# Reordering the seams between the sublayers of a two-layer transformer kernel

## What was changed

Five things change at each seam:

- The two entry banks hold even and odd blocks instead of (0, 1, 4, 5) and (2, 3, 6, 7). VectorE scales odd blocks (1, 3 for tile 0; 1, 3, 5, 7 for tile 1) and ScalarE the others, instead of whole quarters.
- Normalising is two passes of 512 strided elements, even blocks (`n_even`) and then odd blocks (`n_ready`), instead of one of 1024.
- In an ffn's entry of tile 1 TensorE transposes ahead of the last block of unit 0's `up`, and half of unit 1's `up` stands ahead of turn 0; ScalarE and VectorE do the entry before silu(0) and hidden(0).
- VectorE's hidden(1) goes before the w_lo of slot 4.
- In the seams from the hybrid and the ffn before another ffn or mla, one low half (`entry_lo` 2) moves behind `gated(s, 1)` and one (`entry_lo` 3) between the variance and the normalising.

```diff
@@ -206,6 +206,7 @@
         dve_step = sem("dve_step")
         var_ready = sem("var_ready")
         rstd_ready = sem("rstd_ready")
+        n_even = sem("n_even")
         n_ready = sem("n_ready")
         n_tr = sem("n_tr")
         hf_act = sem("hf_act")
@@ -470,17 +471,23 @@
 
             return Y[t] if subs[s][0] == "ffn" else (G[t], T[t])
 
-        ENTRY_ACT = ((0, 2, 3), (0, 2))
-        ENTRY_DVE = ((1,), (1, 3))
-
-        def entry_count(quarters, s, t):
-
-            return 4 + (s - 1) * (len(quarters[0]) + len(quarters[1])) + t * len(quarters[0])
+        ENTRY_DVE = ((1, 3), (1, 3, 5, 7))
+
+        def entry_act(s, t, q):
+
+            return 4 + (s - 1) * 8 + t * 4 + q + 1
+
+        def entry_dve(s, t, n):
+
+            return 4 + (s - 1) * 6 + t * 2 + n + 1
 
         def turned(k):
 
-            n = k // 4 * 2 + k % 2
-            return slice(n * P, (n + 1) * P)
+            return slice(k // 2 * P, (k // 2 + 1) * P)
+
+        def even_odd(ap, v):
+
+            return ap.rearrange("p (n v c) -> p v n c", v=2, c=P)[:, v]
 
 
         block = ctx.enter_context(nc.Block())
@@ -774,20 +781,18 @@
                 if t == 0:
                     act.wait_ge(mods_ready, s)
                 act.wait_ge(h_ready, 4 * u)
-                own, other = entry_count(ENTRY_ACT, s, t), entry_count(ENTRY_DVE, s, t)
                 for q in range(4):
-                    if q in ENTRY_ACT[t]:
-                        if q == 3:
+                    for k in (2 * q, 2 * q + 1):
+                        if k in ENTRY_DVE[t]:
+                            continue
+                        if k == 5:
                             act.wait_ge(n_tr, 2 * u + 2)
-                        for k in (2 * q, 2 * q + 1):
-                            mm = nc.scalar.activation(scratch[:, k * P:(k + 1) * P], entry_banks(s, t)[q % 2][:, turned(k)],
-                                                      ACT.Identity, bias=mod_B[:, s, k:k + 1], scale=mod_G[:, s, k:k + 1])
-                        mm.then_inc(hf_act, 1)
-                        own += 1
-                        act.wait_ge(hf_act, own)
-                    else:
-                        other += 1
-                        act.wait_ge(hf_dve, other)
+                        mm = nc.scalar.activation(scratch[:, k * P:(k + 1) * P], entry_banks(s, t)[k % 2][:, turned(k)],
+                                                  ACT.Identity, bias=mod_B[:, s, k:k + 1], scale=mod_G[:, s, k:k + 1])
+                    mm.then_inc(hf_act, 1)
+                    act.wait_ge(hf_act, entry_act(s, t, q))
+                    if 2 * q + 1 in ENTRY_DVE[t]:
+                        act.wait_ge(hf_dve, entry_dve(s, t, q))
                     nc.scalar.activation(hT_hi[:, 2 * q:2 * q + 2, t * P:(t + 1) * P],
                                          scratch[:, q * 256:q * 256 + 256].rearrange("p (k n) -> p k n", k=2), ACT.Copy)\
                         .then_inc(h_hi_ready, 1)
@@ -842,11 +847,11 @@
                         nc.scalar.activation(fT_hi[:, i % 2, :], T[i % 2][:, 0:CW], ACT.Copy).then_inc(fT_hi_ready, 1)
 
                     for i in range(LAST + 1):
+                        if i == 0 and s > 0:
+                            enter(s, 1)
                         silu(i)
                         if s == 0 and i == 0:
                             split_hi(2)
-                        if i == 0 and s > 0:
-                            enter(s, 1)
                         if s == 0 and i == 1:
                             split_hi(4)
                         for n in mid_slots(i):
@@ -1062,14 +1067,13 @@
                 dve.wait_ge(h_ready, 4 * u)
                 if t == 0:
                     dve.wait_ge(mods_ready, s)
-                quarter_blocks(s, t, 1)
-
-            def quarter_blocks(s, t, q):
-
-                for k in (2 * q, 2 * q + 1):
-                    op = nc.vector.tensor_scalar(scratch[:, k * P:(k + 1) * P], entry_banks(s, t)[1][:, turned(k)],
-                                                 mod_G[:, s, k:k + 1], mod_B[:, s, k:k + 1], ALU.mult, ALU.add)
-                op.then_inc(hf_dve, 1)
+                for k in ENTRY_DVE[t][:2]:
+                    entry_block(s, t, k)
+
+            def entry_block(s, t, k):
+
+                nc.vector.tensor_scalar(scratch[:, k * P:(k + 1) * P], entry_banks(s, t)[1][:, turned(k)],
+                                        mod_G[:, s, k:k + 1], mod_B[:, s, k:k + 1], ALU.mult, ALU.add).then_inc(hf_dve, 1)
 
             def entry_lo(s, t, q):
 
@@ -1082,31 +1086,57 @@
             def enter(s, t):
 
                 entry_blocks(s, t)
-                entry_lo(s, t, 0)
-                quarter_blocks(s, t, 3)
-                for q in range(1, 4):
+                for q in range(4):
                     entry_lo(s, t, q)
+                    if t == 1 and q < 2:
+                        entry_block(s, t, 2 * q + 5)
 
             def seam(s):
 
                 entry_blocks(s + 1, 0)
+                early = early_third(s + 1)
                 if subs[s][0] == "mla":
                     for q in range(4):
                         entry_lo(s + 1, 0, q)
-                    gated(s, 0)
-                    added(s, 0)
-                    gated(s, 1)
                 else:
                     entry_lo(s + 1, 0, 0)
-                    gated(s, 0)
+                gated(s, 0)
+                if subs[s][0] != "mla":
                     entry_lo(s + 1, 0, 1)
-                    added(s, 0)
+                added(s, 0)
+                first = step.n
+                if early:
                     entry_lo(s + 1, 0, 2)
-                    gated(s, 1)
+                gated(s, 1)
+                if early:
                     entry_lo(s + 1, 0, 3)
-                    if early_third(s + 1):
-                        split_lo(base[s + 1] + 2)
+                    split_lo(base[s + 1] + 2)
+                elif subs[s][0] != "mla":
+                    entry_lo(s + 1, 0, 2)
                 added(s, 1)
+                dve.wait_ge(dve_step, first)
+                stats_of(1, 0)
+                dve.wait_ge(dve_step, step.n - 1)
+                stats_of(1, 1)
+                variance()
+                if subs[s][0] != "mla" and not early:
+                    entry_lo(s + 1, 0, 3)
+                normalize(s, 1)
+
+            def variance():
+
+                step.wait()
+                step(nc.vector.bn_aggr(mean_var[:, :], stats[:, :, :]))
+                step.wait()
+                nc.vector.tensor_scalar(var_eps[:, :], mean_var[:, 1:2], LN_EPS, None, ALU.add).then_inc(var_ready, 1)
+
+            def normalize(s, t):
+
+                dve.wait_ge(rstd_ready, 2 * s + t + 1)
+                for v in range(2):
+                    own = even_odd(x[:, t, :], v)
+                    nc.vector.tensor_scalar(own, own, mean_var[:, 0:1], rstd[:, 0:1], ALU.subtract, ALU.mult)\
+                        .then_inc((n_even, n_ready)[v], 1)
 
             def of_pieces(tile, s, first, count, each=1):
 
@@ -1225,10 +1255,7 @@
                     c = slice(half * 512, half * 512 + 512)
                     dve.wait_ge(dve_step, step.n - 1)
                     step(nc.vector.bn_stats(stats[:, half, :], x[:, t, c]))
-                step.wait()
-                step(nc.vector.bn_aggr(mean_var[:, :], stats[:, :, :]))
-                step.wait()
-                nc.vector.tensor_scalar(var_eps[:, :], mean_var[:, 1:2], LN_EPS, None, ALU.add).then_inc(var_ready, 1)
+                variance()
                 if s == last_sub:
                     dve.wait_ge(ln_rows_in, 32 * (last_sub + 1))
                     step(nc.vector.scalar_tensor_tensor(out=x[:, t, :], in0=x[:, t, :], scalar=mean_var[:, 0:1],
@@ -1239,9 +1266,7 @@
                                                    in1=ln_rows[:, 1, :], op0=ALU.mult, op1=ALU.add)\
                         .then_inc(x_ready, 1)
                     return
-                dve.wait_ge(rstd_ready, u + 1)
-                nc.vector.tensor_scalar(x[:, t, :], x[:, t, :], mean_var[:, 0:1], rstd[:, 0:1],
-                                        ALU.subtract, ALU.mult).then_inc(n_ready, 1)
+                normalize(s, t)
 
             def scale_shift(s, t):
 
@@ -1534,9 +1559,10 @@
                                                 ALU.subtract).then_inc(fT_ready, 1)
 
                     for i in range(20):
-                        hidden(i)
                         if i == 0 and s > 0:
                             enter(s, 1)
+                        if i != 1 or s == 0:
+                            hidden(i)
                         if s == 0 and i == 0:
                             split_lo(2)
                         if s == 0 and i == 1:
@@ -1552,6 +1578,8 @@
                         if i == 0 and s > 0 and not early_third(s):
                             split_lo(base[s] + 2)
                         for n in end_slots(i):
+                            if i == 0 and n == 4 and s > 0:
```

(19 more changed lines are left out.)

## The program it belongs to

```python
def swiglu(h, w_gate, w_up, w_down):
    return (jax.nn.silu(h @ w_gate) * (h @ w_up)) @ w_down
...
def modulated_sublayer(x, mod, g, b, fn, res_w):
    shift, scale, gate = mod[:, 0, None, :], mod[:, 1, None, :], mod[:, 2, None, :]
    y = fn(x * (1.0 + scale) + shift)
    return layer_norm(DEEPNORM_ALPHA * x + res_w * (1.0 + gate) * y, g, b)
...
        x = modulated_sublayer(x, mod[:, 0], ln_g[layer, 0], ln_b[layer, 0], ffn_pre, 0.5)
        x = modulated_sublayer(x, mod[:, 1], ln_g[layer, 1], ln_b[layer, 1], mixer, 1.0)
        x = modulated_sublayer(x, mod[:, 2], ln_g[layer, 2], ln_b[layer, 2], ffn_post, 0.5)
```

## Where the time went without the edit

| | |
|---|---|
| time, median of 3 | 1075.19 us (1074.13 to 1075.66) |
| span of the profiled execution | 1072.5 us |
| PE (TensorE) busy | 1028.6 us, 96% |
| DVE (VectorE) busy | 797.6 us, 74% |
| ACT (ScalarE) busy | 495.1 us, 46% |
| POOL (GpSimd) busy | 73.0 us, 7% |
| DMA | 254.80 MB, mean 238 GB/s |
| PEclk | 9 or more tenths in all slices but the first (7) and one (8) |

### Profiler output for the unedited kernel

One profiled execution on the slowest core, in us unless ns is written; L12 is line 12 of the kernel. 1 busy time (PEld: TensorE's weight loads), 2 busy tenths in 40 slices (PEclk: granted clock), 3 DMA queues, 4 the chain that ended last, 5 costly groups with the idle time before them and its releaser, 6 DMA issues.

```text
span 1072.5 us, 13324 instructions
## 1 busy us (share of the span) xinstructions
PE 1028.6 (96%) x5104; PEld 857.2 (80%) x5104; DVE 797.6 (74%) x1147; ACT 495.1 (46%) x721; POOL 73.0 (7%) x161
## 2 busy tenths in 40 slices
PE   8899999999998999999999999999988899999996
PEld 7788888789976778888887888888878777888885
DVE  5678889777797687888778778877756677666455
ACT  2443434446767453434435344443456554434340
POOL 1000000001311000000000000000441000000000
PEclk9799999999999999999999999999899999999999
DMA  9899999736332489979848988972223338666531
GB/s 370 338 338 357 365 379 385 254 120 210 111 119 89 157 327 350 325 271 344 292 152 339 322 306 279 382 267 82 85 79 118 119 136 305 230 229 219 196 118 39
DMA packets 72321, 254.80 MB, mean 238 GB/s; under 512 B 8769, under 2 KB 10049, under 8 KB 72258
## 3 DMA queue, kind: packets, MB, share of 16 engines
q1 hardware_dynamic: 68946, 242.91, 62.8%
q0 software_dynamic: 3168, 10.52, 3.1%
q10 hardware_dynamic: 144, 0.52, 0.2%
HBM read 252.85 MB, written 1.07 MB: 237 GB/s over the span
## 4 chain that ended last, share of the span: by engine, by line
PE 79%; DVE 9%; issue 3%; ACT 3%; DMA 3%; POOL 1%; SPq 0%; DVEq 0%; ACTq 0%; POOLq 0%
PE bank L1600 24%; PE bank L1604 24%; PE bank L1603 24%; DVE w_lo L1039 3%; DMA w_raw<-in_w_dram 2%; PE bank L1966 2%; ACT w_hi L768 1%; PE bank L1914 1%; PE bank L1703 1%; PE bank L1726 1%; DMA w_raw<-in_ada_w_dram 1%; POOL arena L722 1%; PE bank L1693 1%; ACT arena L783 1%; PE bank L1595 1%
## 5 line engine op out<-in xcount | busy, mean ns | idle before, releaser
L1039 DVE TENSOR_TENSOR w_lo<-w_raw,w_hi 128x2048 fp32r<-128x2048 f32 (+2 forms) x162 | 355.5, 2216 | 28.3 <-ACT w_hi L768 28.3
L1600 PE MATMUL bank<-w_hi,hT_hi 128*128 128x512 f32 (+3 forms) x880 | 353.1, 401 | 4.3 <-DVE hT_lo L1078 4.3
L1604 PE MATMUL bank<-w_lo,hT_hi 128*128 128x512 f32 (+3 forms) x880 | 343.5, 390 | 0.0
L1603 PE MATMUL bank<-w_hi,hT_lo 128*128 128x512 f32 (+3 forms) x880 | 342.8, 390 | 0.0
L768 ACT ACTIVATE w_hi<-w_raw 128x2048 fp32r<-128x2048 f32 (+2 forms) x162 | 300.2, 1856 | 37.0 <-DMA w_raw<-in_w_dram 29.7
L1600 PEld LDWEIGHTS bank<-w_hi,hT_hi 128*128 128x128 f32 x880 | 168.7, 192 | 35.1 <-DVE hT_lo L1078 3.6
L1604 PEld LDWEIGHTS bank<-w_lo,hT_hi 128*128 128x128 f32 x880 | 168.2, 191 | 34.4
L1603 PEld LDWEIGHTS bank<-w_hi,hT_lo 128*128 128x128 f32 x880 | 168.8, 192 | 30.4
L838 ACT ACTIVATE arena<-bank 128x256 f32<-128x256 f32 x88 | 33.7, 383 | 313.2 <-PE bank L1604 313.2
L1050 DVE SCALAR_TENSOR_TENSOR arena<-arena,c_row 128x1024 f32<-128x1024 f32 x136 | 161.9, 1220 | 9.0 <-DMA cols<-in_cols_dram 8.1
L1600 PE MATMUL bank<-w_hi,fT_hi 128*128 128x512 f32 x352 | 138.3, 393 | 3.6 <-DVE fT_lo L1533 3.6
(11 more groups left out here) (231 smaller groups left out, 876.1 us busy)
## 6 DMA issues: line engine op xcount, KB each, us to landing
w_raw<-in_w_dram SPq DMA_DIRECT2D x310, 512.0 KB, 5.3
arena<-in_ada_w_dram SPq DMA_DIRECT2D x140, 512.0 KB, 7.1
gate_row<-gate_scratch POOLq DMA_DIRECT2D x6, 512.0 KB, 4.8
arena<-in_ln_g_dram POOLq DMA_DIRECT2D x6, 512.0 KB, 5.0
arena<-in_ln_b_dram POOLq DMA_DIRECT2D x6, 512.0 KB, 7.6
w_raw<-in_w_dram SPq DMA_DIRECT2D x8, 256.0 KB, 2.9
w_raw<-in_w_dram SPq DMA_DIRECT2D x8, 192.0 KB, 2.8
gate_row<-in_ada_w_dram SPq DMA_DIRECT2D x2, 512.0 KB, 12.9
```

The costliest lines, as they stand in the source:

```text
L1039: nc.vector.tensor_tensor(w_lo[:, j0 % RING, 0:n], w_raw[:, j0 % RAW, 0:n], w_hi[:, j0 % RING, 0:n].bitcast(F32), ALU.subtract)\
L1600: mm = nc.tensor.matmul(dst, a_hi, b_hi, start=start, stop=False)
L1603: nc.tensor.matmul(dst, a_lo, b_hi, start=False, stop=False)
L1604: return nc.tensor.matmul(dst, a_hi, b_lo, start=False, stop=stop)
```

## A guess before measuring

TensorE was taken to bound the kernel, busy 1028.6 of 1072.5 us, with gains only at idle seams. The terms 1.9 + 0.6 - 0.8 gave 1.7 us faster, 1073.5 us, between 1071.3 and 1076.0 us.

## On the chip

About level: a run takes 0.26% more time than it did.

The changed kernel takes 1076.41 us (median of 17 runs, 1072.65 to 1080.36) where the kernel before takes 1074.13 us (median of 17, 1071.07 to 1075.67): ratio 1.0026, 95% interval 1.0014 to 1.0037. It is slower, by some 1.5 to 4 us. The 1075.19 us stated ahead of the prediction is the median of three of these 17 runs of the kernel before.

A forecast was written before the change was run, and what follows sets the result against it.

The forecast's parts named there:

- The late silu: ffn entries: silu(0) behind the whole entry on ScalarE makes turn 0, fT_lo and third slot's w_lo about 1.2 us later.
- The cover of 0.68 us: Seam into ffn: transposing before unit 0's last block covers 0.68 us of the 0.99 us hT_lo wait; counted as given back.
- hidden(1) ahead of the third w_lo: ffn entries: turn 1 no longer waits behind three w_lo, about 0.6 us in each of three, 1.9 us.
- The half passes: Seams: even blocks free perhaps 0.3 us earlier; counted as 0.3 us at the hybrid entry and 0.3 us at the last seam.
- A load that starts 1.2 us later: Behind the hybrid, at 391.48: the load ScalarE awaits behind w_lo starts 1.2 us later, taking back about 0.8 us.
- The other way: All three ffn entries: late silu delays w_lo and reloads by 1.4 us, strided passes dearer; about 1077.5 us; slower 0.14.
- TensorE runs at full granted clock: Whole kernel: TensorE busy for 1028.6 of 1072.5 us at full granted clock, so only its idle time at seams can pay.

## Afterwards

### Why the prediction was wrong

The forecast was 1073.5 us, 1.7 us less than the 1075.19 us then known, between 1071.3 and 1076.0 us. The kernel took 1076.41 us, and the kernel before, by more runs, 1074.13 us: ratio 1.0026 [1.0014, 1.0037], slower, and just outside the range.

**The main cause** is the new order of the first units of an ffn: silu(0) and the first hidden product stand behind the whole entry of tile 1, and turn 0 behind half of unit 1's up product. With the old order put back and all else left changed, the kernel took 0.9987 of the time before [0.9977, 0.9997] instead of 1.0026; with the new order alone on the old kernel it took 1.0074. Most of that cost in the changed kernel is one instruction: behind the hybrid and the mla, ScalarE has to load silu's table (1.28 us). The old order had the load in a gap ahead of a silu that waited for TensorE; the new one has it between the last hT_hi and silu(0), on the path to the first turn. One tiny silu ahead of the entry, which does nothing but bring the load forward, shortened those two ffn entries by 1.29 and 1.31 us and left the third at 37.75 us (37.74 without it), and brought the kernel to 1.0005 [0.9988, 1.0022]. Of the 3.40 us by which the old order shortened the three entries, that is 2.6 us; by the ratios, which tell less since their intervals overlap, it is 0.21 of 0.39%.

The rest of the order's cost is not the late silu. With the load off the path, and between the ffns in any case, the hidden product was ready before TensorE came to turn 0, and turn 0 did not wait; it stood behind TensorE's wait for hT_lo and behind half of unit 1's up product (2.9 us). fT_hi, fT_lo and w_lo came late by that alone, and the down product waited 0.45 to 0.47 us for w_lo. This is read from the traces; TensorE's part of the order was not run alone.

PE's waits in the three entries add up so: turn 1's are gone (-1.96 us), those for hT_lo are 0.52 us shorter, the one for fT_lo is gone (-0.24 us), turn 0 waits 2.14 us and the down product 1.39 us. That is +0.8 us of the +1.31 us; the other 0.5 us stands as busy time of PE.

The Trainium skill, "ScalarE: Activation LUTs", section "What ACT_TABLE_LOAD costs", gives about 1283 ns for the load and about 1380 ns more for a drain, 2.66 us a switch. This trace has the first part only: the load at 386.34 ends at 387.62 and the silu starts at 387.64, and taking it off the path gave back 1.3 us, not 2.7. The same page, section "Table sets: the hidden batching unit", says that identity and copy are in every set. The traces agree: behind the early silu, the entry's identities and copies and then silu(0) run with no other load.

**Step by step.**

- *The late silu makes turn 0, fT_lo and w_lo of the third slot about 1.2 us late, and the down product just gets its w_lo.* This is the step that failed, by its size and by what it left out. Counted from tile 1's transposes, the first fT_hi came 5.85 us later instead of 3.66 us between ffns, and 7.13 instead of 3.67 us behind the hybrid; the transposes themselves started 0.5 us earlier. So the delay is 1.7 us between ffns and 3.0 us where the table is loaded, and the down product did not get its w_lo in time in any of the three. The prediction had not looked at what ScalarE did in its gap: the table load at 373.67 us stood in the trace of before. It also put down to silu alone a delay that TensorE's own order makes where there is no load.
- *The cover of 0.68 us is given back in the ffn entries, no more.* More than that. The wait for hT_lo, which it was to cover, fell only from 0.99 to 0.78 us between ffns. And there are new waits: the down product waited 0.47, 0.45 and 0.47 us for w_lo, and behind the hybrid and the mla turn 0 waited 1.07 us. The sum held nothing for them.
- *hidden(1) ahead of the third w_lo gives 0.6 us in each of three entries, 1.9 us.* The right mechanism, and too small: alone it shortened the entries by 2.97 us in sum, ratio 0.9977. In the changed kernel this gain is there too, and hides part of the loss.
- *The half passes give about 0.3 us each, which makes 0.3 us at the hybrid entry and 0.3 us at the last seam.* What the passes give is near: with one pass the three ffn entries took 0.60 us more in sum, the hybrid one 0.26 us more, and PE's wait for x ahead of the ffn behind the mla was 1.54 instead of 1.24 us. So the 0.3 us at the last seam came. The hybrid entry got longer all the same, 12.72 us instead of 12.45 us from tile 0's to tile 1's transposes: something else of the change costs 0.5 us there.
- *A load that starts 1.2 us later takes back 0.8 us behind the hybrid.* It did not. The transfers were issued 3.4 us later counted from the transposes (392.07 - 381.87 against 383.24 - 376.43), but ScalarE's copy of the slot started only 0.3 us later (397.25 - 381.87 against 391.48 - 376.43), and the wait of 0.24 us for fT_lo was gone.
- *The other way, 1077.5 us, by a late silu that delays w_lo by 1.4 us at all three entries, and dearer passes.* The measured 1076.41 us lies nearer to this than to the forecast. It was right that w_lo would be late at all three, and it came later still (1.7 and 3.0 us); the passes were not dearer but helped. Slower had got a chance of 0.14.
- *TensorE runs at full granted clock.* Not everywhere: 0.97 to the first entry and in the rest of the hybrid, 0.95 in the rest of the mla. In the entries it was 1.00 before and after, so the argument does not suffer.

**What stays open.** The entries account for +1.58 us in the profiled pair, less the 0.28 us won ahead of the ffn behind the mla, the timed ratio for some 2.8 us, with 1.5 at the low end of its interval. In all six changed or edited kernels the timed difference lies 0.5 to 1.8 us above that of the three ffn entries. Whether that is the scatter of the clock or something outside the entries was not tested. With the old order put back, the other parts together gave 0.9987, and hidden(1) alone 0.9977, with entries 0.88 us shorter in sum; so by the traces the banks by even and odd blocks, the passes and the moved hT_lo together cost about that (the two intervals of the ratios overlap). The passes gained where they were taken out, so the cost is more likely in the banks or the moved hT_lo. With the new banks the first hT_hi of a tile waits for a VectorE block (ScalarE idle 0.48 to 0.51 us before it), which fits, but the banks were not run alone.

### What to carry to other kernels

Before moving work of ScalarE ahead of a function of another table set, see where its table load stands now: a load in a gap is free, and in this kernel the same load behind a busy stretch cost its 1.3 us on the path. A tiny activation of that function in an earlier gap keeps it free. When a change has several parts, time each alone: here one part alone gave 0.23% and another alone cost 0.74%, and together they looked like one small loss. Such parts need not add up: the new order cost the three entries 6.30 us on the old kernel and 3.40 us on the changed one, mainly because with hidden(1) moved up the late w_lo no longer hold up turn 1 (three waits of 1.64 to 1.67 us with the order alone, none in the changed kernel). And before putting a delay down to one engine, look at whether the next one waited: between the ffns turn 0 did not, so its own engine's order had made it late. And when the profiled executions differ by more than the medians, cut them at landmarks of equal work; here that found the 1.6 us of the change among 6 us of difference.

### What the runs showed of the hardware

- The table load was issued as soon as ScalarE was free, ahead of the wait of the silu that needs it: with the old unit order put back, w_hi took 374.91 + 1.90 us, the load started at 376.83 and ran 1.28 us, and then ScalarE waited 1.12 us for PE before the silu at 379.24.
- Two passes of 512 elements with gaps of 128 (1.00 us together) cost only 0.19 us more than one of 1024 (0.81 us).
- Stretches of the same code differed between executions by up to 3 us with the granted clock of TensorE and with single waits: the rest of the hybrid took 131.99 us at 0.97 and 135.20 us at 0.96; PE's busy time for it went from 123.98 to 126.19 us, and 0.87 us more was a wait for w_lo that comes and goes (none in the kernel with the old unit order put back, whose hybrid code is the same).
